# Order of the half solves in the scans, of the key eviction, and of the first copies for the routed experts

### Which function is being tuned?

```python
def wkv_scan(s0, r, w, k, v, kk, a, reverse):
    def step(s, inp):
        r_t, w_t, k_t, v_t, kk_t, a_t = inp
        sa = jnp.einsum('bhij,bhj->bhi', s, -kk_t)
        s = s * w_t[:, :, None, :] + sa[..., None] * (kk_t * a_t)[:, :, None, :] + v_t[..., None] * k_t[:, :, None, :]
        return s, jnp.einsum('bhij,bhj->bhi', s, r_t)
...
def moe(h, P, l):
...
    hid = jax.nn.silu(jnp.einsum('nd,edf->nef', hf, P['exp_gate'][l])) * jnp.einsum('nd,edf->nef', hf, P['exp_up'][l])
    routed = jnp.einsum('nef,efd->nd', hid * combine[..., None], P['exp_down'][l])
```

### Which lines change?

In the scans the joining block is no longer multiplied with the inverses. The first half is solved alone (`solve_half`, part 0), its solution is copied to `USB`, the joining block carries it into the right-hand side of the second half (`carry`, added by VectorE), and the second half is solved (part 1). `XU`, `ZS` and the copy by GpSimd go. At level 4 ScalarE copies the two level products before the two tiles of transposed keys. In the routed experts ScalarE copies the first rows (`turned(0)`) ahead of the conditional loads, the third of these loads moves behind the first pair's gate, and the zeros of one room are written by VectorE and no longer by GpSimd.

```diff
...
-                    _, S = first_half(n)
-                    eng.wait_ge(inv_ready, 2 * LEVELS * (n + 1))
-                    if n:
-                        eng.wait_ge(u_filled, n)
-                    do(eng.tensor_copy(XU[S, :, :], XX2[n % 2][S, 1 - d, :, :]), side_ready)
...
                 gather(X_RING)
-                do(eng.memset(more_w[1], 0.0), blank)
                 eng.wait_ge(list_ready, 2)
...
-                def solved(n):
-
-                    eng.wait_ge(u_filled, n + 1)
-                    do(eng.activation(USB, ps[:, 3, :], ACT.Copy, scale=-1.0), u_ready)
+                def solved(n, part):
+
+                    r = first_half(n)[part]
+                    eng.wait_ge(u_filled, 2 * n + part + 1)
+                    do(eng.activation(USB[r, :], ps[r, 3, :], ACT.Copy, scale=-1.0), u_ready)
...
                     for h, b in enumerate((0, 6)):
-                        do(eng.activation(by_half(BF[S, :, :], h), ps[S, b, 4 * HALF_P:8 * HALF_P].rearrange("p (j t) -> p j t", j=QT),
+                        do(eng.activation(by_half(BF[F, :, :], h), ps[F, b, 4 * HALF_P:8 * HALF_P].rearrange("p (j t) -> p j t", j=QT),
                                           ACT.Copy), gb_ready)
+                    if n:
+                        solved(n - 1, 0)
                     if more:
                         decays(n + 1)
                     if n:
-                        solved(n - 1)
+                        solved(n - 1, 1)
                     for lv in range(1, LEVELS):
+                        for g in range(2):
+                            eng.wait_ge(y_filled, 2 * LEVELS * n + 2 * lv + g + 1)
+                            do(eng.activation(YS[:, g, :], ps[:, (0, 6)[g], 0:4 * HALF_P], ACT.Copy), y_ready)
                         if lv == 4:
                             eng.wait_ge(tm_filled, n + 1)
                             do(eng.activation(BTM, ps[:, 3, :], ACT.Copy), tm_ready)
                             do(eng.activation(KTM, ps[:, 4, :], ACT.Copy), tm_ready)
-                        for g in range(2):
-                            eng.wait_ge(y_filled, 2 * LEVELS * n + 2 * lv + g + 1)
-                            do(eng.activation(YS[:, g, :], ps[:, (0, 6)[g], 0:4 * HALF_P], ACT.Copy), y_ready)
...
+                turned(0)
                 eng.wait_ge(more_ready, 1)
                 eng.wait_ge(blank, 2)
                 further(0)
-                eng.wait_ge(blank, X_RING + ROOMS - 1)
-                further(2)
-                eng.wait_ge(blank, X_RING + ROOMS)
+                eng.wait_ge(room_blank, 1)
                 further(1)
-                turned(0)
...
                     if i + 1 < PAIRS:
                         turned(i + 1)
+                    if i == 0:
+                        eng.wait_ge(blank, X_RING + ROOMS - 1)
+                        further(2)
...
-                    F, S = first_half(n)
-                    eng.wait_ge(cross_filled, 2 * n + 1)
-                    do(eng.tensor_copy(ZS[S, :, :], ps[S, 3, :].rearrange("p (u t) -> p u t", u=8)), cross_ready)
-                    eng.wait_ge(cross_filled, 2 * n + 2)
-                    do(eng.tensor_scalar(XU[F, :, :], ps[F, 4, :].rearrange("p (u t) -> p u t", u=8), -1.0, None, ALU.mult), cross_ready)
+                    _, S = first_half(n)
+                    eng.wait_ge(cross_filled, n + 1)
+                    do(eng.tensor_tensor(RSB[S, :], RSB[S, :], ps[S, 4, :], ALU.add), cross_ready)
...
                 do(eng.tensor_copy(share[:, :], lists[:, 1, :]), list_ready)
+                do(eng.memset(more_w[1], 0.0), room_blank)
...
-                            mm = matmul(ps[S, (0, 6)[h], o], BE[r, j, F], AR[r, j, S], start=True, stop=True)
+                            mm = matmul(ps[F, (0, 6)[h], o], BE[r, j, F], AR[r, j, S], start=True, stop=True)
...
-                def cross_y(n):
...
-                def cross_x(n):
...
+                def solve_half(n, part):
+                    r, x = first_half(n)[part], SCANS[n][0] ^ part
+                    if part:
+                        eng.wait_ge(cross_ready, n + 1)
+                    else:
+                        eng.wait_ge(inv_ready, 2 * LEVELS * (n + 1))
+                        eng.wait_ge(tm_ready, 2 * n + 2)
+                        eng.wait_ge(r_ready, 2 * n + 2)
+                    for u in range(8):
+                        o = slice(u * HD, (u + 1) * HD)
+                        mm = matmul(ps[r, 3, o], XX2[n % 2][r, x, u, :], RSB[r, o], start=True, stop=True)
+                    mm.then_inc(u_filled, 1)
+
+                def carry(n):
                     F, S = first_half(n)
-                    eng.wait_ge(inv_ready, 2 * LEVELS * (n + 1))
                     eng.wait_ge(gb_ready, 4 * n + 4)
-                    eng.wait_ge(tm_ready, 2 * n + 2)
+                    eng.wait_ge(u_ready, 2 * n + 1)
                     for u in range(8):
+                        o = slice(u * HD, (u + 1) * HD)
+                        mm = matmul(ps[S, 4, o], BF[F, u, :], USB[F, o], start=True, stop=True)
                     mm.then_inc(cross_filled, 1)
...
-                def solve(n):
...
                 def results(n):
                     c, AR = SCANS[n][1], AR2[n % 2]
-                    eng.wait_ge(u_ready, n + 1)
+                    eng.wait_ge(u_ready, 2 * n + 2)
...
                     block_grams(n)
                     if n:
-                        cross_y(n - 1)
+                        solve_half(n - 1, 0)
                     if more:
...
                         decay_or_rate(n + 1, 0)
                     if n:
-                        cross_x(n - 1)
+                        carry(n - 1)
                     level_y(n, 0, 0)
                     level_y(n, 0, 1)
                     if n:
-                        solve(n - 1)
+                        solve_half(n - 1, 1)
                     if more:
                         decay_or_rate(n + 1, 1)
...
                 last = len(SCANS) - 1
-                cross_y(last)
-                cross_x(last)
-                solve(last)
+                solve_half(last, 0)
+                carry(last)
+                solve_half(last, 1)
                 results(last)
```

More of the change, by code:

```diff
@@ L234, in program @@
         YS = at(B1, 2, 4 * HALF_P); B1 += 512
-        ZS = YS.rearrange("p g n -> p (g n)").rearrange("p (u t) -> p u t", u=8)
         GB = at(B1, 8, HALF_P); B1 += 512
         BF = at(B1, 8, HALF_P); B1 += 512
-        XU = at(B1, 8, HALF_P); B1 += 512
         RSB = at(B1, 512); B1 += 512
@@ L355, in program @@
         queries_ready, gb_filled, gb_ready = lsem("queries_ready"), lsem("gb_filled"), lsem("gb_ready")
-        cross_filled, cross_ready, side_ready = lsem("cross_filled"), lsem("cross_ready"), lsem("side_ready")
+        cross_filled, cross_ready = lsem("cross_filled"), lsem("cross_ready")
         state_written = lsem("state_written")
@@ L372, in program @@
         list_ready, more_ready = lsem("list_ready"), lsem("more_ready")
-        blank = lsem("blank")
+        blank, room_blank = lsem("blank"), lsem("room_blank")
         more_landed = [lsem(f"more{i}_landed") for i in range(ROOMS)]
@@ L753, in _ @@
                 mod_rows(MOD_B + 5, 2)
-                def solved(n):
-                    eng.wait_ge(u_filled, n + 1)
-                    do(eng.activation(USB, ps[:, 3, :], ACT.Copy, scale=-1.0), u_ready)
+                def solved(n, part):
+                    r = first_half(n)[part]
+                    eng.wait_ge(u_filled, 2 * n + part + 1)
+                    do(eng.activation(USB[r, :], ps[r, 3, :], ACT.Copy, scale=-1.0), u_ready)
                 for n, (d, c) in enumerate(SCANS):
                     more = n + 1 < len(SCANS)
-                    _, S = first_half(n)
+                    F, _ = first_half(n)
                     eng.wait_ge(gb_filled, n + 1)
@@ L796, in _ @@
                                           ps[:, b, 0:QT * HD].rearrange("p (j i) -> p j i", j=QT), ACT.Copy), r_ready)
-                solved(len(SCANS) - 1)
+                for part in range(2):
+                    solved(len(SCANS) - 1, part)
                 eng.wait_ge(state_written, 16)
@@ L1765, in level_x @@
                     mm.then_inc(xy_filled, 1)
-                def cross_y(n):
+                def solve_half(n, part):
[11 more added lines that the diff above has]
+                def carry(n):
                     F, S = first_half(n)
-                    eng.wait_ge(inv_ready, 2 * LEVELS * (n + 1))
                     eng.wait_ge(gb_ready, 4 * n + 4)
-                    eng.wait_ge(tm_ready, 2 * n + 2)
+                    eng.wait_ge(u_ready, 2 * n + 1)
                     for u in range(8):
-                        mm = matmul(ps[S, 3, u * HALF_P:(u + 1) * HALF_P], BF[S, u, :], XX2[n % 2][S, SCANS[n][0], u, :],
-                                    start=True, stop=True)
-                    mm.then_inc(cross_filled, 1)
-                def cross_x(n):
```

(2 more changed lines are left out.)

### What did one profiled run look like?

How to read it: one execution, slowest core, us unless ns; L and a number is a source line. 1 busy time by engine, 2 the same in 40 slices (tenths; PEclk the granted TensorE clock), 3 DMA queues, 4 the chain that set the end, 5 groups by cost and what they waited for, 6 DMA issues and landing times.

```text
span 2515.5 us, 49912 instructions
## 1 busy us (share of the span) xinstructions
PE 2214.6 (88%) x20674; PEld 1656.4 (66%) x20674; DVE 1125.5 (45%) x1893; ACT 714.3 (28%) x1268; POOL 350.4 (14%) x389
## 2 busy tenths in 40 slices
PE   5999978878997889999779997888799888999996
PEld 3995567666886755555479755767588785554544
DVE  2456655645333522222363676555453354222224
ACT  3323444323222211221133245443222231221211
POOL 0000022210000222322100001222000003232320
PEclk7998898898998899999889989989899989999998
DMA  7334600001325298989652354000032344998986
GB/s 300 118 114 155 249 3 7 2 2 51 126 101 219 87 376 327 349 333 354 243 208 101 129 186 166 3 7 3 3 115 84 148 179 170 346 362 311 352 308 268
DMA packets 69272, 437.97 MB, mean 174 GB/s; under 512 B 23857, under 2 KB 26801, under 8 KB 37425
## 3 DMA queue, kind: packets, MB, share of 16 engines
q1 hardware_dynamic: 37504, 381.94, 39.1%
q0 software_dynamic: 28800, 37.83, 4.5%
q10 hardware_dynamic: 2736, 14.94, 1.4%
HBM read 546.03 MB, written 57.93 MB: 240 GB/s over the span
## 4 chain that ended last, share of the span: by engine, by line
PE 63%; DMA 14%; DVE 13%; issue 4%; ACT 3%; POOL 1%; SPq 0%; ACTq 0%; DVEq 0%; POOLq 0%
PE ps L1465 45%; DMA y_rows<-arena,mat 11%; PE ps L2066 8%; PE ps L2089 5%; PE ps L2053 2%; DVE W_lo L450 1%; DMA arena<-y_rows 1%; DMA h_room<-weights 1%; DVE arena L1239 1%; DVE arena L1138 1%; DVE arena L1152 1%; ACT W_hi L444 1%; DMA branches<-weights 1%; DVE arena L1059 1%; PE ps L1601 1%
## 5 line engine op out<-in xcount | busy, mean ns | idle before, releaser
L1465 PE MATMUL ps<-arena 64*64 64x64 f32 (+5 forms) x8704 | 428.3, 256 | 103.7 <-POOL arena L551 23.5
L1465 PEld LDWEIGHTS ps<-arena 64*64 64x64 f32 (+3 forms) x8704 | 355.8, 157 | 168.1 <-issue 57.6
L1465 PE MATMUL ps<-H_hi,W_lo 128*128 128x384 f32 x768 | 266.5, 347 | 30.5 <-DVE H_lo L948 24.7
L2066 PE MATMUL ps<-arena 128*64 128x256 f32 x1408 | 271.6, 394 | 21.4 <-ACT arena L860 17.0
L1465 PE MATMUL ps<-H_hi,W_hi 128*128 128x384 f32 x768 | 261.4, 340 | 0.0
L1465 PE MATMUL ps<-H_lo,W_hi 128*128 128x384 f32 x768 | 261.4, 340 | 0.0
L444 ACT ACTIVATE W_hi<-slot 128x3072 fp32r<-128x3072 f32 x44 | 122.0, 2772 | 378.5 <-DMA slot<-weights 170.5
L2066 PEld LDWEIGHTS ps<-arena 128*64 128x64 f32 x1408 | 156.9, 141 | 101.1 <-ACT arena L860 19.3
L551 POOL TENSOR_TENSOR arena<-arena,con 128x256 f32<-128x256 f32 x144 | 107.0, 743 | 758.1 <-ACT arena L764 515.1
L450 DVE TENSOR_TENSOR W_lo<-slot,W_hi 128x3072 fp32r<-128x3072 f32 x44 | 147.8, 3358 | 143.4 <-ACT W_hi L444 143.1
L1370 DVE COPY arena<-ps 128x512 f32<-128x512 f32 x100 | 69.2, 692 | 270.3 <-DMA y_rows<-arena,mat 210.6
(11 more groups left out here) (284 smaller groups left out, 3706.6 us busy)
## 6 DMA issues: line engine op xcount, KB each, us to landing
slot<-weights SPq DMA_DIRECT2D x130, 1536.0 KB, 7.1
arena<-weights SPq DMA_DIRECT2D x92, 1536.0 KB, 10.1
h_room<-weights ACTq DMA_DIRECT2D x48, 1536.0 KB
branches<-weights ACTq DMA_DIRECT2D x24, 1536.0 KB
arena<-y_rows SPq DMA_DIRECT2D x8, 1536.0 KB, 18.1
slot<-y_rows SPq DMA_DIRECT2D x4, 1536.0 KB, 8.1
mat<-params SPq DMA_DIRECT2D x3, 1664.0 KB, 12.4
h_room<-weights SPq DMA_DIRECT2D x2, 1536.0 KB, 26.4
```

The lines of the kernel that those rows point to most:

```text
L1465: mm = eng.matmul(*args, **kw)
L2066: mm = eng.matmul(ps[o, 2 + i % 2, 0:256], XT[:, i % 2, k, o], w[h][0][:, k * 256:(k + 1) * 256], start=(k == 0), stop=(k == KD - 1))
```

### What were the times without the change?

| | |
|---|---|
| time, median of 3 runs | 2506.48 us (2499.78 to 2509.34) |
| the profiled execution: its own time, span | 2517.51 us, 2515.5 us |
| mean granted TensorE clock | 0.928 of full speed |
| TensorE matmul busy | 2214.6 us (88%) |
| VectorE, ScalarE, GpSimd busy | 1125.5, 714.3, 350.4 us |
| chain that ended last | TensorE 63%, DMA 14%, VectorE 13%, issue 4%, ScalarE 3%, GpSimd 1% |

### What was expected?

TensorE was taken as nearly always busy in the scans, and idle at the experts' start until ScalarE copied the first rows. Terms: 17 + 15 - 4 = 28 us, 2506 to 2478 us, expected between 2462 and 2498.

### Did it help?

New time over old: 0.9875, so faster.

The changed kernel takes 2479.97 us (median of 16 runs, 2461.81 to 2499.94) against 2511.31 us of the kernel before in the same comparison (16 runs, the three of the table above among them): a ratio of 0.9875, 95% interval 0.9848 to 0.9901, or 31 us less (25 to 38). The profiled execution of it spans 2490.3 us, 25 us less than that of before, at the same mean clock of 0.928.

The account below looks back on a forecast made before the run.

Parts of the forecast that it names:

- the key eviction: Level 4 of the scans: level products copied before the transposed keys save 1.67 us in each of 12 scans, counted as 17.
- an earlier start of the routed experts: Start of the routed experts: first rows copied first, so the stage starts 7.8 us sooner in each of 2 layers, 15 us.
- 4 us back at the solves: Solves of the scans: ten boundaries 1 us slower together, the last solves of two layers 3 us slower.
- the forecast 13: Scan stages: the gain left from 17 us at the key copies after 4 us lost at the solves.
- the step that failed: Routed experts: weight loads are pulled by freed slots and move with the earlier start, so its 15 us are kept.
- held by their transfers: Rival: experts take back the earlier start and the solve stalls each boundary 3 us, about 2520 us; slower had chance 0.03.
- The scan boundary: Between scans: eight of 32 matmuls go, 0.5 us saved; waiting for the half solution costs 0.6; ten boundaries 1 us slower.
- the last solve: End of each layer's scans: a longer chain of copies with nothing beside it, 1.5 us each, 3 us in two layers.

### Why the total was right and its parts were not

**The total.** 2478 us was forecast, 28 us less than the 2506 us known then; 2479.97 us was measured, 31 us less than the kernel before in the same comparison. The sum was 17 us from the key eviction, 15 us from an earlier start of the routed experts, and 4 us back at the solves. The first term held. The second is nothing: with the experts' part alone the kernel took 0.9993 of the time. The scans, with 29 us in the kernel that has the whole change but the experts' part, gained more than the forecast 13. Two errors met, so that the total came out is luck.

**The main cause is the new order of the key eviction**, with 17 of the 31 us. ScalarE makes its copies in the order of its program. Before, it copied two tiles of transposed keys, 1.2 us, ahead of the level product that TensorE needed next, although the product was ready before the transposes (in the scan around 416 us of the profile before, the copies of the keys began at 416.36 and 416.99 us and that of the product, ready at 415.30, at 417.62). TensorE waited 1.7 to 1.8 us for it in ten of the twelve scans and 0.5 us in the last scan of each layer, 18.8 us by the summed waits of both layers. With this order changed alone, these waits are gone and the kernel takes 0.9931 of the time (0.9902 to 0.9959): 17 us, with an interval from 10 to 25. That is the size of the term; agreement to the microsecond is more than such an interval can show. The prediction had counted 1.67 us for each of twelve scans, 20 us, and taken 3 us off for VectorE, which might not follow everywhere. It was something else that was missing: the last scan of each layer has other matmuls between the transposes and the update, and in one layer 4.4 us came back as longer waits on GpSimd's masks and on issue. The waits on VectorE did not grow: those at line L1138 fell from 16.5 to 14.4 us over both layers.

**The routed experts: the step that failed.** The prediction read rightly that ScalarE copied its half of the first rows 7.8 us late, behind the memsets and the conditional loads, and that the first pair would start that much sooner; it did. What failed is the step that its weight loads are pulled by the slots that come free, and so move with the earlier start. The second pair needs weights from a conditional load, which waits for no slot and starts no earlier against the rows. ScalarE issued it 1.3 us after VectorE's copy of the first rows had begun before (874.13 and 872.80 us), and 1.4 us after it now (858.55 and 857.18). By the chain of waits of the kernel after it takes 12 us to land:

```profile
858.55 11.97 DMA h_room<-weights
```

Three conditional loads and two loads for the ring, 1.5 MB each, are under way in the same microseconds; that they are what makes it slow is likely, but was not tested. The transfers of the kernel after, from 856 to 872 us (share of the DMA engines in tenths, in 40 slices):

```profile
DMA  2006896999997999999988999999899999799979
```

Before, the first pair started late and ran until 887.2 us, and by the same 12 us the load would have landed at about 886 (an estimate from its issue at 874.13): the late copy hid it. Now TensorE waits 7.85 us for it, one pair later, and 8.46 us in the second layer. With the experts' part alone the kernel takes 0.9993 of the time (0.9964 to 1.0022); with the whole change without it, 0.9883 against 0.9875 with it. When the first three conditional loads of each layer were left out of the whole change, the second pair followed the first without that wait, and the ratio fell to 0.9822. So the load is what takes the gain back; how the 13 us divide between the missing wait and the fewer bytes was not measured, and no run issued the load earlier. The prediction had named "held by their transfers" as the strongest way to be wrong, and gave it too little weight.

The page "DMA: Bandwidth & Descriptors" of the Trainium skill, section "Queues, rings and completion order", says that each DMA engine takes turns between the queues that have work, a packet at a time. The trace agrees in that neither queue waited for the other: in these 16 us 3.15 MB moved on SyncE's queue and 2.42 MB on ScalarE's. No run here shows the order of the packets.

**The scan boundary and the last solve.** Forecast were 1 us more in ten boundaries together and 3 us more at the two last solves; with the half solves alone the kernel took 3 us more (from 3 less to 9 more). The size is right within that interval, and the sign is not settled by it; the terms are off. The eight matmuls saved in a scan were sized at 0.5 us, from a row of x32 in 2.19 us read as 32 matmuls. They are 16, since each stands in the records twice, and the solve went from 2.19 us to 1.14: 1.05 us a scan. With the halves alone TensorE waited 4.6 us for the half solutions in the ten boundaries, 0.5 us each, where 0.6 was forecast. The last solve has one wait more, of about 0.8 us, and fewer matmuls: 59.2 and 58.2 us from the copy of the grams to the last copy of the solution before, 59.4 in both layers with the halves alone, so 0.2 and 1.2 us more where 1.5 was forecast. By the saved matmuls and these waits the ten boundaries would be 6 us shorter. It is not in the time, and the profile of the halves alone names where it went: TensorE's busy time in the scans fell by 12 us, and it waited 13 us more for GpSimd's masks and 6 us for the half solution, over both layers. Another part is the granted clock: two scans of this profile took 49.6 and 47.0 us at a clock of 0.74 and 0.75, where the same scans had taken 44.1 and 42.5 us at 0.88 before. Whether the halves bring that clock was not tested.

**What stays open.** Changed alone, the parts add up to 16 us (17 from the keys, 2 from the experts, 3 back at the halves), and the whole change is worth 31. Keys and halves together give 29 us (0.9883, 0.9849 to 0.9917), so by the timed runs the halves would be worth some 12 us once the keys are moved, and nothing before. That there is something beyond the keys is clear of the noise: the intervals of the keys alone (0.9902 to 0.9959) and of the whole change (0.9848 to 0.9901) do not meet. The scan stages of the profiles don't show it: 516.2 and 510.9 us in the two kernels that move the keys and keep the old solve, 509.8 and 513.9 us in the two that have the halves too. But each of these is one execution, up to 12 us away from the median of its kernel.

The runs list a mean granted clock beside their time, and it accounts for much of this. Within a kernel, the time falls by about 15 us when that clock rises by 0.01 (an estimate: one slope for the 108 runs that list a clock). Taken at equal clock by this slope, the key eviction alone is worth 17 us, keys and experts 15, keys and halves 21, and the whole change 22, while the halves alone cost 2 and the experts alone 3, each within some 3 to 5 us. So the halves are worth about 5 us once the keys are moved. The other 9 of the 31 us would be a higher clock: 0.934 in the mean of the runs of the whole change, 0.931 and 0.929 in the runs of the kernel before that list it. Whether the change brings that clock, and why the halves pay only when the keys are moved, no run shows.

### What carries over to other kernels?

On an engine that works in order, copy first what another engine waits for next, and put copies for later use behind it; the wait to look for is one of the busiest engine on a copy whose input was ready earlier. Before counting an earlier start as gained, go to the second and third consumer and ask for each of their inputs when its transfer is issued and when it lands: a load whose issue does not move will take the gain back one step later. And a total that comes out right proves none of its terms; each needs a run of its own.

### What was not expected of the hardware?

TensorE's granted clock was low in some stretches right behind the waits of the scans, but not in most, and no run shows that such a short wait brings it down. In the kernel before, two of the twelve updates that followed the wait on the key copies ran at a granted clock of 0.52 and 0.57 (between the levels of 1.2 and 2.4 GHz) and took 3.08 and 2.86 us for 80 records; a table by stretches, whose last columns are the clock, the DMA share and GB/s:

```profile
418.05:421.13 3.08, 3.02 (x80) 2.68 (x80) 1.84 (x3) 0.37 (x1) 0.00 (x0) 0.52 0.02 5
462.16:465.02 2.86, 2.81 (x80) 2.46 (x80) 1.83 (x3) 0.37 (x1) 0.00 (x0) 0.57 0.00 0
```

With the key eviction changed, 80 records of the same shape took 1.91 us at clock 1.00 a little further on in the scan. But in the other ten scans of the kernel before, eight of them with the same wait of 1.7 to 1.8 us, the first 64 records of the update took 1.16 us, as fast as without the wait; in the two above they took 1.91 and 1.69 us. And in the first of the two the clock had been 0.50 already in the matmuls from 402.7 to 414.3 us, and up at 0.92 only in the 1.8 us ahead of the wait.

With the long waits in the routed experts the lower clock moves with the wait. Before, the first pair, after 8.59 us of idle time, ran at 0.61 and took 5.90 us; after the change the first pair ran at 1.00 in 3.67 us, and the second, behind the 7.85 us wait, at 0.71 (5.04 us). The three stretches of the kernel after, first, second and third pair:

```profile
858.00:861.60 3.60, 3.60 (x32) 2.20 (x32) 0.00 (x0) 0.00 (x0) 2.22 (x2) 1.00 0.97 388
870.66:875.70 5.04, 5.04 (x33) 3.11 (x33) 0.00 (x0) 0.00 (x0) 0.00 (x0) 0.71 1.00 419
878.84:882.40 3.56, 3.56 (x33) 2.21 (x32) 0.74 (x2) 0.45 (x1) 1.00 (x1) 1.00 0.84 271
```

The page "TensorE: Matmul & The Clock Gate" of the Trainium skill, Part 1, says that the clock has two levels and that an engine left idle is put on the lower one. The trace agrees with 0.61 and 0.71 behind the long waits and 1.00 in the pairs without one.
